# Two gaps in SBUF: 256 bytes in front of the arena, 128 instead of 192 in front of the weight buffers

**Trace summary.** How to read it: one execution, slowest core, us unless ns; L and a number is a source line. 1 busy time by engine, 2 the same in 40 slices (tenths; PEclk the granted TensorE clock), 3 DMA queues, 4 the chain that set the end, 5 groups by cost and what they waited for, 6 DMA issues and landing times.

```text
span 3354.0 us, 59341 instructions
## 1 busy us (share of the span) xinstructions
PE 3336.8 (99%) x19746; PEld 2930.5 (87%) x19746; DVE 2238.2 (67%) x2874; ACT 1745.4 (52%) x2588; POOL 533.8 (16%) x502
## 2 busy tenths in 40 slices
PE   9999999999999999999999999999999999999999
PEld 8888888888888888888888888888888888888888
DVE  7878587777744565655555699766687655655544
ACT  5455565555544554544444555554565554544443
POOL 0215111111100011111100066511100111111000
PEclk9999999999999999999999999999999999999999
DMA  6535555555566555555566655545556555555665
GB/s 214 163 114 157 183 171 190 189 189 191 187 193 189 179 180 194 188 188 192 188 190 191 215 175 175 190 156 160 172 192 199 192 188 192 189 188 191 186 194 174
DMA packets 176036, 616.21 MB, mean 184 GB/s; under 512 B 20912, under 2 KB 21584, under 8 KB 175568
## 3 DMA queue, kind: packets, MB, share of 16 engines
q1 hardware_dynamic: 175520, 609.84, 57.0%
q10 hardware_dynamic: 432, 5.24, 0.4%
HBM read 610.81 MB, written 4.19 MB: 183 GB/s over the span
## 4 chain that ended last, share of the span: by engine, by line
PE 94%; DVE 3%; issue 1%; ACT 1%; DMA 1%; POOL 0%; DVEq 0%; SPq 0%; ACTq 0%; POOLq 0%
PE acc L462 59%; PE acc L465 30%; DVE weights_low L312 1%; PE ps_wide L391 1%; PE acc L477 1%; ACT weights_high L305 0%; PE ps_narrow L2551 0%; PE ps_wide L2527 0%; PE acc L480 0%; DVE halves_memory L567 0%; PE ps_scale L2932 0%; DMA weights_raw<-in_w_in 0%; DMA weights_raw<-in_w_diff_branch 0%; DVE halves_memory L3010 0%; ACT arena L801 0%
## 5 line engine op out<-in xcount | busy, mean ns | idle before, releaser
L462 PE MATMUL acc<-moving_halves,weights_high 128*128 128x512 f32 x6304 | 1971.2, 394 | 1.9 <-DVE x_T L2820 1.9
L312 DVE TENSOR_TENSOR weights_low<-weights_raw,weights_high 128x1024 fp32r<-128x1024 f32 (+1 forms) x1172 | 1431.2, 1235 | 716.7 <-ACT weights_high L305 715.7
L305 ACT ACTIVATE weights_high<-weights_raw 128x1024 fp32r<-128x1024 f32 (+1 forms) x1172 | 1207.8, 1032 | 768.7 <-PE acc L465 741.9
L465 PEld LDWEIGHTS acc<-moving_halves,weights_low 128*128 128x128 f32 x6304 | 1183.8, 188 | 262.0
L465 PE MATMUL acc<-moving_halves,weights_low 128*128 128x256 f32 x6304 | 1244.8, 279 | 0.0
L462 PEld LDWEIGHTS acc<-moving_halves,weights_high 128*128 128x128 f32 x6304 | 957.5, 188 | 12.0 <-issue 9.8
L462 PE MATMUL acc<-gated_halves,weights_high 128*128 128x512 f32 x2024 | 627.9, 392 | 0.0
L561 ACT ACTIVATE cross_products<-acc 128x256 f32<-128x256 f32 x503 | 193.0, 384 | 666.3 <-PE acc L465 666.2
L465 PEld LDWEIGHTS acc<-gated_halves,weights_low 128*128 128x128 f32 x2024 | 380.1, 188 | 83.5
L584 POOL TENSOR_TENSOR stage_scratch<-unscaled,token_scale 128x256 f32<-128x256 f32 x260 | 215.0, 827 | 1279.9 <-DVE unscaled L567 802.4
L465 PE MATMUL acc<-gated_halves,weights_low 128*128 128x256 f32 x2024 | 399.3, 279 | 0.0
(11 more groups left out here) (384 smaller groups left out, 2008.7 us busy)
## 6 DMA issues: line engine op xcount, KB each, us to landing
weights_raw<-in_w_in SPq DMA_DIRECT2D x268, 512.0 KB, 3.9
weights_raw<-in_ffn_up SPq DMA_DIRECT2D x176, 512.0 KB, 4.5
weights_raw<-in_ffn_w_gate SPq DMA_DIRECT2D x176, 512.0 KB, 4.2
weights_raw<-in_ffn_w_up SPq DMA_DIRECT2D x176, 512.0 KB, 4.8
weights_raw<-in_ffn_w_down SPq DMA_DIRECT2D x160, 512.0 KB, 3.9
weights_raw<-in_ffn_down SPq DMA_DIRECT2D x80, 512.0 KB, 3.8
weights_raw<-in_w_out SPq DMA_DIRECT2D x64, 512.0 KB, 3.9
weights_raw<-in_ffn_w_down SPq DMA_DIRECT2D x32, 256.0 KB, 2.7
```

Source lines behind the costliest of these rows:

```text
L305: core.nc.scalar.activation(core.high[:, slot, k0:nk, :].rearrange("p a b -> p (a b)"), core.raw[:, slot, k0 * P:nk * P], ACT.Copy).then_i ...
L312: core.nc.vector.tensor_tensor(core.low[:, slot, k0:nk, :].rearrange("p a b -> p (a b)"), core.raw[:, slot, k0 * P:nk * P], core.high[:, s ...
L462: core.nc.tensor.matmul(acc[:, t % 2, :, :], core.high[:, u % SLOTS, k, :], parts[:, prod.first[t] + k0 + k, :, :], start=(k0 + k == 0), s ...
L465: core.last = core.nc.tensor.matmul(acc[:, t % 2, 0, :], core.low[:, u % SLOTS, k, :], parts[:, prod.first[t] + k0 + k, 0, :], start=False ...
```

**Old kernel.**

- median of 3 runs: 3356.85 us (3355.34 to 3358.34)
- the profiled execution: 3355.8 us, span 3354.0 us, granted clock 1.000
- TensorE busy (matmul): 3336.8 us, 99% of the span, 19746 matmuls
- weight loads: 2930.5 us, 87%, 19746
- VectorE, ScalarE, GpSimd busy: 2238.2 us, 1745.4 us, 533.8 us
- chain that ended last: 94% TensorE, of that L462 59% and L465 30% of the span
- DMA: 184 GB/s mean

**Reference program.**

```python
h = rms_norm(x, pre_mix_norm);  p = h @ w_in            # feeds four mixers
y = concatenate([y_a, y_b, y_c, y_d]) @ w_out           # the mixers' outputs
x = x + rms_norm(y, post_mix_norm)
hid = causal_dwconv(h @ ffn_up)                         # 2048 -> 2 * 5632
x = x + rms_norm((gelu(gate) * val) @ ffn_down, ...)    # 5632 -> 2048
# second layer: swiglu, projections into two attentions, gated branches, w_out, swiglu
x = x + 0.5 * ((silu(h @ w_gate) * (h @ w_up)) @ w_down)
```

**Modification.** A tensor of 64 float32 values for each partition (256 bytes), used by nothing, is allocated ahead of the arena, and the unused tensor ahead of the weight buffers has 32 values (128 bytes) instead of 48 (192 bytes). `x_T` and `halves_memory` stay where they are. The arena, and with it all sets of halves but `h`, lies 256 bytes higher. The three weight buffers and all small buffers behind them lie 256 - 64 = 192 bytes higher. No instruction is added, removed or moved on any engine; addresses alone differ.

```diff
         self.h_mem = self.sb("halves_memory", [P, KT, 2, S], F32)
         self.h = self.over(self.h_at, "moving_halves", KT)
 
+        self.sb("before_arena", [P, 64], F32)
         self.arena_at = nc.sbuf_base
         self.arena = self.sb("arena", [P, ARENA_TILES, S], F32)
         self.g_parts = self.over(self.arena_at, "gated_halves", FF_TILES)
         self.y_parts = self.over(self.arena_at + 28 * S * 4, "gated_branch_halves", KT)
-        self.sb("before_weights", [P, 48], F32)
+        self.sb("before_weights", [P, 32], F32)
         self.raw = self.sb("weights_raw", [P, SLOTS, KG * P], F32)
```

**Forecast.** TensorE's matmul stream was taken as the bound, busy 3336.8 of 3354.0 us. Terms of +29.0, -0.8, +1.4 and -0.3 sum to +29.3 us on the profiled 3355.8, giving 3385 and a median of 3386 us; range 3320 to 3400.

**After the run.** Change in run time: +0.69%.

The changed kernel takes 3380.24 us (median of 6 runs, 3379.25 to 3380.63) against 3357.7 us before (6 runs); the ratio is 1.0069 with a 95% interval of 1.0059 to 1.0078: slower by 0.7%. The profiled execution takes 3379.25 us, 23.45 us more than the one before.

The account below looks back on a forecast made before the run.

Parts of the forecast that it names:

- The price of a group: TensorE's groups of four matmuls: 690.0 to 696.6 ns on h and arena sets, the reverse on the mixed halves.
- a period of 128 bytes: Operand-to-weights distance: 0, 128, 256 and 384 cost alike, 64, 192 and 448 alike; 3386 us, chance 0.36.
- The count of groups: 4388 groups on h and the arena sets, all taken to go from 690.0 to 696.6 ns.
- The term of +29.0 us: 4388 groups on h and the arena sets going from 690.0 to 696.6 ns each.
- -0.8 us on the mixed halves: 120 groups on the mixed halves going from 696.6 to 690.0 ns.
- +1.1 on the joined matmuls: Joined matmuls: +1.4 us on the gated halves, -0.3 us on the mixed halves.
- Nothing happens: Rival: place, not distance, slows the mixed halves, or no distance matters; every group keeps its time, 3357 us; chance 0.17.
- The far side: Rival: period 256, new distances 128 and 384 farthest from a meeting at 0; faster, 3326 us; chance 0.33.
- A small step back: Rival: period 512, straight line of 2.2 ns per 64 bytes; +9.7 us on 4388 groups, 3366 us; chance 0.14.

**Why the prediction was right, and where it was not.**

**Forecast and size.** The forecast was 3386 us, slower, and 3380.24 was measured; the mechanism was placed where it is, in the distance between the operand and the weights that TensorE reads side by side, with nothing to see on the other engines.

**The price of a group** (+6.6 ns at 384 and 128, -6.6 ns on the mixed halves) came out: the earlier trace rows became 22.29 and 22.30 us, became 22.08.

**The reason for it was wrong.** The step from 0 to 128 and 384 rested on a period of 128 bytes, chosen as the shortest that fits two points. The period is 256. That 0 and 128 cost the same in sum with two different rhythms was luck for the forecast, and 64, which the prediction held to be like 192 and 448, costs 693.3 instead of 690.0 ns. Had the change gone to 64 and 320, the same argument would have forecast no change and missed 12 us (3368.35 against 3355.91).

**The count of groups was too large.** The term of +29.0 us took 4388 groups at full price. Of these, 3220 paid it: 3220 x 6.6 = 21.3 us predicted, 21.4 measured. The other 1168, in the three products in which TensorE is interrupted by other matmuls or waits for operands, should have paid 7.7 us by the same price and paid 2.8. Compared group by group, the 936 of them that take under 760 ns paid 5.9 us, nearly the price, and the 232 that wait or are interrupted became 3.1 us shorter. TensorE's idle time in these products fell from 9.8 to 8.0 us: it waits less for what comes from elsewhere when its own stream is slower. The other 1.3 of the 3.1 us lie where the profile counts TensorE as busy; that they are waits as well is inferred. The branch product shows it. In the changed kernel (view by tile):

```profile
L463 PE MATMUL acc<-branch_halves,weights_high x192: 387/393/499, 2477.2 to 2548.3; 128*128 128x512 f32 x192
L463 PE MATMUL acc<-gated_branch_halves,weights_high x256: 387/392/398, 2548.8 to 2637.5; 128*128 128x512 f32 x128
```

and before:

```profile
L462 PE MATMUL acc<-branch_halves,weights_high x192: 387/392/499, 2461.5 to 2532.7; 128*128 128x512 f32 x192
L462 PE MATMUL acc<-gated_branch_halves,weights_high x256: 388/392/394, 2533.2 to 2621.0; 128*128 128x512 f32 x128
```

From the first matmul on the branch halves to the first on the gated branch halves it takes 2548.8 - 2477.2 = 71.6 us, and before 2533.2 - 2461.5 = 71.7: the product as a whole takes no longer, as its 66 groups under 760 ns paid 0.5 us and its other 30 became 0.5 us shorter. In the first product 89 of the 336 groups last over 760 ns, before and after, and the group right behind such a one is slow at a good distance too: 698.0 ns before, 698.1 after (45 groups). The earlier trace rows had shown such slow groups, of 705 ns, ahead of the settled stream; the sum didn't use them. The remaining small terms were -0.8 us on the mixed halves, measured -0.8, and +1.1 on the joined matmuls, measured +0.5, half of it.

**The rivals.** "Nothing happens" fell by the two traces alone: with an operand on a multiple of 128 or 64 past one, and the weights likewise, all four pairs now stand, and the fast ones are those in which the two differ. By the rule of the Trainium skill, "SBUF — State Buffer", section "Who interferes with whom", that TensorE's read ports for the moving operand and for weight loads are independent and that it waits for nobody, no distance would matter. The runs disagree on the time: from 690.0 to 713.3 ns a group by distances alone, up to 2.1% of the whole time. "The far side" had the right period and the wrong shape: the best tried place is 192 and not 128, and the curve doesn't rise or fall evenly from 0. "A small step back" had the period of 512 and is excluded by the kernel with the arena's move alone.

**What stays open.** That the two reads meet in SBUF is argued: the distance to the loaded weights decides, the raw ones have no part, and the pace is the same whether a split is just writing or not (with the gated halves at 160, in the first down product, the 17 groups with at most 60 ns of a split beside them take 706.8 ns, the others 706.6 to 706.7). No run took the weight load out from beside the stream, and none moved the writes of the high and low weights without their reads. Why a group alternates between two sets of distances, why the same matmuls fall into one rhythm or another, and why 192 is best, isn't explained by any run. Alike places off the steps of 32 are untried.

**What to carry to other kernels.**

Where matmuls follow one another without a gap, compare the distances between starts for different operands in one trace: a per cent between two operands of the same shape is a sign that addresses matter, and a gap of some bytes between the buffers is worth a sweep over a whole period, for high and low weights alike. Two measured points give the size of such an effect but not its period; the places in between have to be run, and when the period turns out longer, what stood alike under the shorter one has to be worked out again. A price for each matmul is paid in full only where the stream runs undisturbed, so count the groups that wait or restart apart.

**What the runs showed of the hardware that was not expected.**

- The time of a group of four matmuls hangs on the distance between the moving operand and the loaded weights with a period of 256 bytes, and unevenly: 690.0 ns at 192, 693.3 at 64, 696.7 at 128, 706.7 at 160.
- High and low weights 64 or 96 bytes apart, modulo 256, cost more than either place alone: 713.3 ns with the high ones at 64 and the low ones at 160, where alike places give 693.3 and 706.7.
- The same matmuls at the same addresses can run in several lasting rhythms: 703.3 and 706.6 ns at 96, 693.4 and 706.6 with the high weights at 176 and the low ones at 48.
- The prices of undisturbed groups mostly stand on steps of 3.33 ns, from 690.0 to 713.3.
